# Hybrid diffusion layer on 8 cores: four modulation vectors computed as single rows in quarters of the TensorE array, then spread over the token rows

## The chip, the cores and the metric

The kernel runs on the 8 cores of one Trainium2 chip (two dies of four cores, cores 0 to 3 and 4 to 7). Each core computes 64 of the 512 output tokens. The metric is the time of the slowest core in device microseconds (us). The cores don't wait for each other inside the kernel.

## What is computed

One layer of a diffusion backbone. Six vectors of 1024 numbers ("modulation") come from one conditioning vector `c` and a weight of 1024 x 6144; two of them shift and scale the layer's input, and the four late ones (gate of the mixer, shift, scale and gate of the feed-forward part) are used only after the mixer:

```
mx = (jax.nn.silu(c) @ ada_w[i] + ada_b[i]).reshape(bsz, N_MOD, 1, D_MODEL)
hx = modulate(rmsnorm(x, norm_mix[i]), mx[:, 0], mx[:, 1])
zx = hx @ w_in[i]
...                      # attention, S5 state space, Hyena convolution, three gates
x = x + mx[:, 2] * merge_branches(zx, (a_x, s_x, e_x), branches, w_out[i])
x = x + mx[:, 5] * swiglu(modulate(rmsnorm(x, norm_ffn[i]), mx[:, 3], mx[:, 4]),
                          ffn_w_gu[i], ffn_w_down[i])
return rmsnorm(x, final_norm)
```

Everything is fp32; TensorE multiplies either in fp32 or in two fp32r parts (`_hi`, `_lo`).

## The kernel before

The program is written out by hand for each engine, with semaphores between them. It has four phases, separated by `phase_end(k)`, at which PE, ACT and DVE wait for one another.

- Phase 1: input statistics, the first two modulation vectors, the input projection. Phase 2: attention. Phase 3: the S5 state space. Phase 4: the Hyena convolution. After it the branch merge, the output projection and the feed-forward part (here "the tail").
- All large weights come through SP's queue in 1 MB pieces (`plain_chunk`), in an order that is computed once. Up to the tail there are five slots, `plain0` to `plain4`; a piece's transfer is issued when the piece before it in its slot has been used (`close(...)` of its last matmul).
- `ada(v, b)` computes late vector v into PSUM bank b: 8 steps over k of two matmuls, the stationary operand being `silx`, silu(c) repeated in 64 equal columns, so that all 64 token rows hold the same result. The two halves of the 1024 columns go to the upper and the lower 64 partitions (`folded`, L570). Vectors 1 and 2 are computed near the end of phase 3, vectors 0 and 3 in the passes it=0 and it=2 of phase 4.
- `ada_out(v, b)` on DVE adds the bias and puts the result into `mxF[:, v, :]`, 128 partitions (two halves of 64 token rows) x 512.
- Behind vectors 1 and 2 stand in PE's program the matmuls "Y" (L954), the S5 read-out. Y waits for the states, which DVE (`steps`) and POOL (`psteps`) compute.
- A pass it of phase 4, on the four engines: DVE makes four products j (`tmp`, L1600), ACT rounds each (`y_hi`, L1177), POOL takes the rest (`y_lo`, L2165), and PE then runs the back transform "c". Beside it PE computes the filter spectrum of the next pass (`filter_spectrum`, L563 to L565), which waits for POOL's `y_lo` of the taps (`hsl`). `ada` stands in front of `filter_spectrum` there. Before "c" can start DVE also has to write `nyl`.
- The first two modulation vectors are computed at the start in the quarter form already: `silc` has 32 columns, of which two (c and c_ctx) are not zero, and four matmuls of 32 columns (L622) take the four quarters of the columns.
- `cst` (L1184, first transfer of ACT's queue) holds all constants, 128 x 1149 numbers.

Of the kernel before, what the change touches and what calls it, by code (L numbers as in the profile page):

```python
# [26 lines left out]
P = 128  # L27
HP = P // 2
# [36 lines left out]
PI = 3.1415925  # L65


C_WIDTHS = [("ID", P), ("GS", 4), ("GCOS", 4), ("GSIN", 4), ("GSINN", 4), ("ALT", P), ("ALTROW", P), ("ALTOWN", P), ("E9", 9), ("FOLD", HP),
            ("PAIR", P), ("SWAP", ROPE), ("ORDER", 2 * NCH), ("EDGE", TH), ("ROPE", 2 * 16), ("VC1", 59), ("VC2", 36), ("VC3", 3)]
C_AT = {}  # L70
C_N = 0
# [18 lines left out]
def build(nc, a, out):  # L90
# [3 lines left out]
    with ctx:  # L94
# [38 lines left out]
        ident = const("ID")  # L133
        vc1, vc2, vc3 = const("VC1"), const("VC2"), const("VC3", 64)
        silc = r("silc", [P, KD, 32])
        silx = r("silx", [P, KD, HP])
        modx = r("modx", [P, 16])
        modc = r("modc", [P, 16])
        amix = r("amix", [P, 2, KD])
# [378 lines left out]
        def _(pe):  # L518
# [66 lines left out]
            def gate(j, b):  # L585
                own_product(b, ("gate", j), lambda k: ho[:, k, 1:TO + 1], KD)

            def ada(v, b):
                own_product(b, ("ada", v), lambda k: silx[:, k, :], KD)

            def branch(j, b):
                own_product(b, ("branch", j), lambda k: bT[j % 2][:, k, :], 4)
# [21 lines left out]
            close(pe.matmul(bank(5, TA - T), ones[:, :], dg[:, T:TA], start=True, stop=True), "ss", "R")  # L614


            pe.wait_ge(s["silu"], 2)
            open_(2, "ada")
            for k in range(KD):
                c, w = plain_chunk()  # L620
# [321 lines left out]
            signal_spectra(0)  # L942
            ada(1, 0)
            ada(2, 4)

            pe.wait_ge(s["steps"], 1)
            pe.wait_ge(s["psteps"], 1)
# [72 lines left out]
            for it, (half_, o) in enumerate(CONVS):  # L1020
                y_hi, y_lo = ybuf[it % 2]
                open_(4, ("Ny", it))
                close(nyquist(filters(it)[3], 0), "hy", ("Gn", it))
                if o == 0:
                    pe.wait_ge(s["ul0"], half_ + 1)
                else:
                    pe.wait_ge(s["utl"], 2 * (half_ + 1))
                if it:
                    signal_spectra(it, (lambda j: taps(it + 1, j)) if it < 3 else lambda j: None)
                close(nyquist(signal(half_)[1], HC), "hy", ("Un", it))  # L1030
                mark(("Un", it))
                if it == 2:
                    mark(None)
                if it in (0, 2):
                    ada((0, 3)[it // 2], 5)
                if it + 1 < len(CONVS):
                    for j in range(4):
                        filter_spectrum(it + 1, j)
                else:
                    gate(2, 5)  # L1040
                pe.wait_ge(s["ytl"], 4 * (it + 1))
                pe.wait_ge(s["nyq"], it + 1)
                if o == 0:

                    if half_ == 0:
                        pe.wait_ge(s["iv"], 2)
                    for t in range(2):
                        b = 6 + t
                        open_(b, ("c", it, t))
                        ts = slice(t * P, (t + 1) * P)  # L1050
                        for sign in range(2):
                            for j in range(4):
                                i = (j // 2 + sign) % 2
                                mm3(bank(b, HC, sign * HC), (iv_hi[:, i, j, ts], iv_lo[:, i, j, ts]),
                                    tuple(y[:, j, i * HC:(i + 1) * HC] for y in (y_hi, y_lo)), j == 0, j == 3 and sign == 0)
                        pe.matmul(bank(b, HC, HC), alt_row[:, :], nyh[:, :], start=False, stop=False)
                        close(pe.matmul(bank(b, HC, HC), alt_row[:, :], nyl[:, :], start=False, stop=True),
                              "hy", ("c", it, t))
                else:

                    if half_ == 0:
                        pe.wait_ge(s["ofl"], 1)
                    open_(6, ("c", it))
                    for j in range(4):
                        for x in range(2):
                            for y in (y_hi, y_lo):
                                pe.matmul(bank(6, HC), own_ft[:, j, x, :], y[:, j, x * HC:(x + 1) * HC],
                                          start=(j == 0 and x == 0 and y is y_hi), stop=False)
                    pe.matmul(bank(6, HC), alt_own[:, :], nyh[:, :], start=False, stop=False)
                    close(pe.matmul(bank(6, HC), alt_own[:, :], nyl[:, :], start=False, stop=True),  # L1070
                          "hy", ("c", it))

                    pe.wait_ge(s["ys"], half_ + 1)
                    open_(7, ("e", half_))
                    for i in range(2):
                        ins = pe.matmul(bank(7, TO, i * TO), ysum[:, i * P:(i + 1) * P], const("FOLD"), start=True, stop=True)
                    close(ins, "hy", ("e", half_))
                mark(("c", it) if o else ("c", it, 1))
# [62 lines left out]
        def _(act):  # L1141
# [4 lines left out]
            def after():  # L1146

                if not settled[0]:
                    act.drain()
                settled[0] = False  # L1150
                return act
# [37 lines left out]
            act.wait_ge(s["zero"], 1)  # L1189
            cs = vc1[:, VOFF["c"]:VOFF["c"] + 2 * KD].rearrange("p (x k) -> p k x", x=2)  # L1190
            after().activation(silc[:, :, 0:2], cs, ACT.Silu).then_inc(s["silu"], 1)
            after().activation(silx[:, :, :], cs[:, :, 0:1].to_broadcast([P, KD, HP]), ACT.Silu).then_inc(s["silu"], 1)

            for i in range(KD // 2):
                act.wait_ge(ld[f"part{i}"], 16)
# [196 lines left out]
            def table(o, x, name, which):  # L1392
                act.wait_ge(ld[which], 32)
                copy(o[:, :, :, :], x[:, :, :, :]).then_inc(s[name], 1)

            def chunk_weights(q):
                for part in range(2):
                    for d in range(2):
                        b = 2 + d
                        wait(act, ends[("WT", q, part, d)])  # L1400
                        copy(WT[:, part, 4 * d:4 * d + 4, :].rearrange("p a n -> p (a n)"), bank(b)).then_inc(bank_free[b], 1)
                        wait(act, taken[("WT", q, part, d)])
                        act.drain().then_inc(s["WT"], 1)
# [51 lines left out]
            unit_out(("branch", 0), tmp[0][:, :])  # L1455

            table(iv_hi, iv_in[0], "iv", "part2")
            act.wait_ge(s["psteps"], 1)
            load_filter(1)
            act.wait_ge(s["ul0"], 2)  # L1460
# [40 lines left out]
            for it, (half_, o) in enumerate(CONVS):  # L1501
                y_hi = ybuf[it % 2][0]
                for j in range(4):
                    if it in (1, 2) and j == 0:
                        taps_hi(it + 1, 0)
                        taps_hi(it + 1, 1)
                    act.wait_ge(s["yt"], 4 * it + j + 1)
                    copy(y_hi[:, j, :], tmp[j % 2][:, :]).then_inc(s["yth"], 1)
                    if it == 0 and j:
                        filter_out(1, j - 1)  # L1510
                if it < 3:
                    for j in range(3 if it == 0 else 0, 4):
                        filter_out(it + 1, j)
# [836 lines left out]
def _constants(core, vectors):  # L2350
# [19 lines left out]
    put("ALT", np.tile(sign[:, None], (1, P)))  # L2370
    put("ALTROW", np.tile(sign[None, :], (P, 1)))
    put("ALTOWN", np.tile(sign[None, :] * (np.arange(P) < TO), (P, 1)))
    put("E9", np.tile(np.arange(9.0), (P, 1)))
    put("FOLD", np.tile(np.eye(HP), (2, 1)))
    put("PAIR", np.tile(np.eye(HP), (2, 2)))
# [111 lines left out]
```

## Time and profile before

| | |
|---|---|
| time, median of 3 runs | 656.62 us (654.87 to 657.94) |
| the profiled execution | 653.76 us, span of its slowest core 651.9 us |
| PE busy | 504.4 us (77%) |
| DVE busy | 340.9 us (52%) |
| ACT, POOL busy | 189.0 us, 172.1 us |
| HBM read | 111.83 MB, 172 GB/s over the span |

PE is TensorE's matmuls, PEld its weight loads, DVE VectorE, ACT ScalarE, POOL GpSimd, SP the engine whose queue issues the weight transfers. A name with "q" (SPq, ACTq, DVEq) is an engine's sequencer. "<-" in brackets names what an engine waited for. An fp32 matmul shows in the trace as two records: a group of "x48" is 24 instructions. PEclk is the granted TensorE clock as a share of 2.4 GHz.

### The profile page before, as it was taken

What the parts mean: (1) busy time and instruction counts of PE and PEld (TensorE: products, weight loads), DVE (VectorE), ACT (ScalarE), POOL (GpSimd) and SP (SyncE); (2) the same over time, 40 slices, a digit from 0 to 9 for tenths busy, and PEclk for the clock granted to TensorE, in tenths of its full rate; (3) what the DMA queues carried; (4) which work ended last, traced back from release to release, by engine and by line L of the source; (5) the groups of instructions that cost most, each with busy time, mean ns of one, the idle gap of its engine ahead of it and who ended that gap; (6) DMA issues with size and microseconds to landing.
All of it is one profiled execution on the core that took longest, in us unless ns stands there. A gap on an engine that the chain in (4) does not pass through costs nothing.

```text
span 651.9 us, 7885 instructions; the slowest of 8 cores (645.2 to 651.9 us)
## 1 busy us (share of the span) xinstructions
PE 504.4 (77%) x2737; PEld 326.4 (50%) x2737; DVE 340.9 (52%) x631; ACT 189.0 (29%) x276; POOL 172.1 (26%) x244
## 2 busy tenths in 40 slices
PE   1762999778997847878889688789589587599863
PEld 1612887666575314466543365378575573233311
DVE  1689731545375434349899644884858863200101
ACT  3436222423342534265750111231131310200200
POOL 0009980000001880077684011321302311000000
PEclk9985999877999868979978757778679778889998
DMA  8999129201820310213699935270111999999991
GB/s 247 339 335 301 45 59 132 65 2 36 251 88 20 122 64 1 81 67 83 245 276 297 315 109 194 67 256 1 65 65 51 310 315 322 349 338 332 331 358 68
DMA packets 39299, 114.17 MB, mean 175 GB/s; under 512 B 2329, under 2 KB 13209, under 8 KB 35676
## 3 DMA queue, kind: packets, MB, share of 16 engines
q1 hardware_dynamic: 35168, 102.64, 49.4%
q10 hardware_dynamic: 4092, 11.02, 6.7%
q8 instruction: 22, 0.36, 0.2%
q14 instruction: 17, 0.14, 0.1%
HBM read 111.83 MB, written 0.26 MB: 172 GB/s over the span
## 4 chain that ended last, share of the span: by engine, by line
PE 45%; DVE 27%; DMA 10%; ACT 6%; issue 5%; SPq 3%; ACTq 1%; DVEq 1%; POOL 1%; POOLq 0%
PE PS L570 11%; DVE tmp L1600 6%; PE PS L563 6%; PE PS L564 5%; PE PS L565 5%; DMA first_plain<-in_ada_w 5%; DVE sz L1600 4%; DMA late_plain<-in_ffn_w_down 3%; SPq L2343 2%; DVE tw L1600 2%; PE PS L984 2%; DMA uch<-us 2%; PE PS L706 2%; DVE sw L1943 1%; PE PS L790 1%
## 5 line engine op out<-in xcount | busy, mean ns | idle before, releaser
L2165 POOL TENSOR_TENSOR y_lo<-tw,y_hi 128x1024 fp32r<-128x1024 f32 x8 | 19.0, 2370 | 109.7 <-ACT y_hi L1177 109.7
L570 PE MATMUL PS<-late_plain,mT 128*64 128x512 f32 (+1 forms) x184 | 39.3, 587 | 1.7 <-ACTq L1549 1.7
L563 PE MATMUL PS<-h_hi,whi 128*128 128x512 f32 x80 | 33.9, 424 | 6.6 <-DVE wlo L1603 6.6
L570 PE MATMUL PS<-plain,silx 128*64 128x512 f32 x128 | 33.6, 682 | 3.5 <-DMA plain<-in_ada_w 3.5
L1603 DVE TENSOR_TENSOR wlo<-raw,whi 128x1024 fp32r<-128x1024 f32 (+1 forms) x14 | 18.2, 1303 | 31.3 <-ACT whi L1170 30.4
L564 PE MATMUL PS<-h_lo,whi 128*128 128x512 f32 x80 | 32.9, 412 | 0.0
L565 PE MATMUL PS<-h_hi,wlo 128*128 128x512 f32 x80 | 32.6, 407 | 0.0
L2165 POOL TENSOR_TENSOR y_lo<-tmp,y_hi 128x512 fp32r<-128x512 f32 x16 | 20.4, 1278 | 41.0 <-ACT y_hi L1177 41.0
L2236 POOL MEMSET cbd<- 128x2048 f32 x1 | 1.8, 1804 | 111.1 <-DVEq L1616 111.1
L1600 DVE TENSOR_TENSOR tmp<-tmp 128x256 f32<-128x256 f32 (+1 forms) x42 | 26.8, 639 | 3.7 <-DVE tmp L1600 0.5
L563 PE MATMUL PS<-y_hi,fw_hi 128*128 128x256 f32 x64 | 20.9, 326 | 7.5 <-POOL y_lo L2165 7.5
L570 PEld LDWEIGHTS PS<-late_plain,mT 128*64 128x64 f32 x184 | 13.3, 142 | 26.6 <-issue 23.5
L1600 DVE TENSOR_TENSOR tmp<-PS,Gs 128x512 f32<-128x512 f32 x32 | 22.1, 692 | 5.9 <-PE PS L565 3.2
L1600 DVE TENSOR_TENSOR tw<-PS,plain 128x512 f32<-128x512 f32 x16 | 11.1, 692 | 26.5 <-PE PS L987 25.8
L1600 DVE TENSOR_TENSOR gF<-PS,gF 128x512 f32<-128x512 f32 (+1 forms) x3 | 1.9, 648 | 42.5 <-PE PS L570 42.0
L606 PE MATMUL PS<-ones,sqc 128*128 128x1 f32 x56 | 12.3, 353 | 14.6 <-DVE sqc L1600 14.6
L563 PE MATMUL PS<-whi,h_hi 128*128 128x512 f32 x32 | 13.5, 422 | 12.3 <-issue 12.3
L1170 ACT ACTIVATE whi<-raw 128x1024 fp32r<-128x1024 f32 (+1 forms) x14 | 14.2, 1014 | 30.3 <-DMA raw<-in_w_in 27.4
L1177 ACT ACTIVATE y_hi<-tmp 128x512 fp32r<-128x512 f32 x16 | 10.1, 630 | 43.0 <-DVE tmp L1600 43.0
L1177 ACT ACTIVATE y_hi<-tw 128x1024 fp32r<-128x1024 f32 x8 | 8.5, 1057 | 47.2 <-DVEq L2021 47.1
L570 PEld LDWEIGHTS PS<-plain,silx 128*64 128x64 f32 x128 | 9.7, 153 | 24.8 <-issue 18.6
L1600 DVE TENSOR_TENSOR tmp<-PS,mxF 128x512 f32<-128x512 f32 x2 | 1.4, 692 | 38.5 <-PE PS L570 38.5
(437 smaller groups left out, 1364.5 us busy)
## 6 DMA issues: line engine op xcount, KB each, us to landing
plain<-in_ada_w SPq DMA_DIRECT2D x21, 1024.0 KB, 11.6
plain<-in_w_in SPq DMA_DIRECT2D x15, 1024.0 KB, 16.4
late_plain<-in_ffn_w_gu SPq DMA_DIRECT2D x13, 1024.0 KB, 22.6
raw<-in_w_in SPq DMA_DIRECT2D x12, 512.0 KB, 6.0
late_plain<-in_ffn_w_down SPq DMA_DIRECT2D x6, 1024.0 KB, 23.9
plain<-in_ffn_w_down SPq DMA_DIRECT2D x5, 1024.0 KB, 23.3
late_plain<-in_ffn_w_gu SPq DMA_DIRECT2D x6, 768.0 KB, 23.4
plain<-in_window SPq DMA_DIRECT2D x4, 1024.0 KB, 12.3
```

What stands on the lines that cost most here:

```text
L563: pe.matmul(o, w[0], x[0], start=first, stop=False)
L564: pe.matmul(o, w[0], x[1], start=False, stop=False)
L565: return pe.matmul(o, w[1], x[0], start=False, stop=last)
L570: ins = pe.matmul(PS[half(hf), 512 * b:512 * b + n], x, w[hf], start=first, stop=last)
L706: ins = pe.matmul(bank(b, 2 * NCH, 2 * NCH * j), uch2[:, 2 * i + j].rearrange("c s m -> c (s m)"), const("ORDER", NCH), start=True, stop=True)
L984: pe.matmul(bank(5, HC), x[:, f0:f0 + P], w[0], start=True, stop=(t > 0))
L1170: after().activation(whi[i][:, 0:kt * n], raw[i][:, 0:kt * n], ACT.Copy).then_inc(s_hi, 1)
L1177: return after().activation(o, i, ACT.Copy)
L1600: return after().tensor_tensor(o, x, y, op)
L1603: return after().tensor_tensor(o, x, hi_.bitcast(F32), ALU.subtract)
L2165: return pool.tensor_tensor(o, x, y, op)
L2343: sp.dma_start(plain_ap(c), plain[c][0]).then_inc(plain_in[slot_of[c]], 16)
```

## The change

`ada` now computes one row instead of 64 equal ones: `silc` (32 columns) is stationary, and four matmuls of 256 columns each take a quarter of the 1024 columns into the quarters of PSUM's partitions. ACT copies this bank (128 x 256) to `arow`. `ada_spread` then makes the 64 token rows of it with a selecting matrix `SEL`: two fp32 matmuls over the whole array, 256 columns each. `ada_out` stays as it was. `silx` is gone with the ScalarE instruction that made it; `cst` grows by 256 columns.

```diff
-C_WIDTHS = [("ID", P), ..., ("E9", 9), ("FOLD", HP),
+C_WIDTHS = [("ID", P), ..., ("E9", 9), ("SEL", 2 * P), ("FOLD", HP),
...
-        silx = r("silx", [P, KD, HP])
+        arow = r("arow", [P, T // 2])
...
             def ada(v, b):
-                own_product(b, ("ada", v), lambda k: silx[:, k, :], KD)
+                open_(b, ("row", v))
+                for k in range(KD):
+                    if k % 2 == 0:
+                        c, w = plain_chunk()
+                    for g in range(4):
+                        n = T // 2
+                        ins = pe.matmul(PS[32 * g:32 * g + 32, 512 * b:512 * b + n], silc[:, k, :],
+                                        w[:, k % 2, g * n:(g + 1) * n], start=(k == 0), stop=(k == KD - 1))
+                    if k % 2:
+                        close(ins, "own", ("plain", c))
+                ends["row", v] = ends["plain", c]
+
+            def ada_spread(v, b, count):
+                pe.wait_ge(s["arow"], count)
+                open_(b, ("ada", v))
+                for i in range(2):
+                    ins = pe.matmul(bank(b, T // 2, i * (T // 2)), const("SEL")[:, i * P:(i + 1) * P], arow[:, :],
+                                    start=True, stop=True)
+                close(ins, "own", ("ada", v))
...
             ada(1, 0)
             ada(2, 4)
+            ada_spread(1, 0, 2)
+            ada_spread(2, 4, 3)
...
                 else:
                     gate(2, 5)
+                if it in (0, 2):
+                    ada_spread((0, 3)[it // 2], 5, 4 + it // 2)
                 pe.wait_ge(s["ytl"], 4 * (it + 1))
...
-            after().activation(silx[:, :, :], cs[:, :, 0:1].to_broadcast([P, KD, HP]), ACT.Silu).then_inc(s["silu"], 1)
...
+            def ada_row(v, b):
+                wait(act, ends["row", v])
+                if v == 2:
+                    wait(act, ends["ada", 1])
+                copy(arow[:, :], bank(b, T // 2)).then_inc(bank_free[b], 1)
+                wait(act, taken["row", v])
+                act.drain().then_inc(s["arow"], 1)
...
             table(iv_hi, iv_in[0], "iv", "part2")
+            ada_row(1, 0)
+            ada_row(2, 4)
             act.wait_ge(s["psteps"], 1)
             load_filter(1)
...
+                    if (it, j) == (0, 0):
+                        ada_row(0, 5)
                     act.wait_ge(s["yt"], 4 * it + j + 1)
                     copy(y_hi[:, j, :], tmp[j % 2][:, :]).then_inc(s["yth"], 1)
...
+                    if (it, j) == (2, 1):
+                        ada_row(3, 5)
```

How PE's program changes at the end of phase 3. These are the rows before from the last two weight pieces of vector 2 (`plain_76`, `plain_77`) to Y and the first row of phase 4; x3 is three more of the same instruction:

```order
769 L570 MATMUL PS<-plain_76,silx 64x512 [waits plain_in0]
770 L570 MATMUL PS<-plain_76,silx 64x512 x3
771 L570 MATMUL PS<-plain_77,silx 64x512 [waits plain_in1]
772 L570 MATMUL PS<-plain_77,silx 64x512 x3
773 L954 MATMUL PS<-bu,cbd 32x64 [waits bank_free1,s_psteps,s_steps]
774 L954 MATMUL PS<-bu,cbd 32x64 x63
775 L984 MATMUL PS<-w_0_191,hidn 128x256 [waits bank_free5,in_w3_0,phase]
```

And the same place now (L975 is Y, L606 the spreading matmuls):

```order
769 L596 MATMUL PS<-plain_76,silc 32x256 [waits plain_in0]
770 L596 MATMUL PS<-plain_76,silc 32x256 x7
771 L596 MATMUL PS<-plain_77,silc 32x256 [waits plain_in1]
772 L596 MATMUL PS<-plain_77,silc 32x256 x7
773 L606 MATMUL PS<-arow,cst 128x256 [waits bank_free0,s_arow]
774 L606 MATMUL PS<-arow,cst 128x256
775 L606 MATMUL PS<-arow,cst 128x256 [waits bank_free4,s_arow]
776 L606 MATMUL PS<-arow,cst 128x256
777 L975 MATMUL PS<-bu,cbd 32x64 [waits bank_free1,s_psteps,s_steps]
778 L975 MATMUL PS<-bu,cbd 32x64 x63
```

Twice as many matmuls of half the columns use each piece, and between the last piece and Y stand two spreads, of which the second waits for ACT.

On ACT, at the start of pass it=0, before (`y_hi_200` is the rounded product, `tmp` DVE's product):

```order
223 L1177 ACTIVATE y_hi_202<-tw_198 128x4x256 [waits s_hs]
224 L1177 ACTIVATE y_hi_200<-tmp_59 128x512 [waits s_yt]
225 L1177 ACTIVATE y_hi_200<-tmp_60 128x512 [waits s_yt]
226 L1485 ACTIVATE Gs<-PS,cst 128x512 [waits s_yt,pe_hy]
227 L1177 ACTIVATE y_hi_200<-tmp_59 128x512 [waits s_yt]
```

and now:

```order
224 L1200 ACTIVATE y_hi_202<-tw_198 128x4x256 [waits s_hs]
225 L1200 ACTIVATE arow<-PS 128x256 [waits pe_own]
226 L1200 ACTIVATE y_hi_200<-tmp_59 128x512 [waits bank_free5,s_yt]
227 L1200 ACTIVATE y_hi_200<-tmp_60 128x512 [waits s_yt]
228 L1517 ACTIVATE Gs<-PS,cst 128x512 [waits s_yt,pe_hy]
```

The copy of the row, which waits for PE's vector 0, has come in ahead of the first rounded product.

## Rows read from the trace of the kernel before

**Rows 1.** Span and mean granted TensorE clock of two cores.

```profile
core 0: 651.6 us, clock 0.836
...
core 3: 651.9 us, clock 0.859
```

**Rows 2.** DMA queue of the weights from 480 us on: packets, MB, share.

```profile
q1 hardware_dynamic: 10352, 45.35, 79.6%
```

**Rows 3.** Chain of work that ended last, tail: start us, us, what.

```profile
620.39 20.70 DMA late_plain<-in_ffn_w_down
```

**Rows 4.** SP's queue in order of time at 499 us: start us, us.

```profile
499.81 0.37 SPq L2343 DMA_DIRECT2D plain<-in_w_in  x1
```

**Rows 5.** PE in order of time, end of phase 3, core 3: start us, us.

```profile
344.16 12.83 PE L570 MATMUL PS<-plain,silx 128*64 128x512 f32 x48
358.61 2.33 PE L570 MATMUL PS<-plain,silx 128*64 128x512 f32 x8 [1.62 <-DMA plain<-in_ada_w]
362.80 2.33 PE L570 MATMUL PS<-plain,silx 128*64 128x512 f32 x8 [1.86 <-DMA plain<-in_ada_w]
366.26 3.77 PE L954 MATMUL PS<-bu,cbd 128*32 128x64 f32 x128 [1.13 <-DVEq L1959]
```

**Rows 6.** The same stretch on core 0.

```profile
361.88 2.33 PE L570 MATMUL PS<-plain,silx 128*64 128x512 f32 x8 [1.57 <-DMA plain<-in_ada_w]
364.14 3.76 PE L954 MATMUL PS<-bu,cbd 128*32 128x64 f32 x128
```

**Rows 7.** PE's weight loads at the start, the quarter form with 512 columns.

```profile
35.35 0.12 PEld L622 LDWEIGHTS PS<-plain,silc 128*32 128x32 f32 x4 [0.31 <-issue]
35.77 0.12 PEld L622 LDWEIGHTS PS<-plain,silc 128*32 128x32 f32 x4 [0.31 <-issue]
```

**Rows 8.** SP's queue, the pieces issued again behind vector 1.

```profile
346.53 4.57 SPq L2343 DMA_DIRECT2D plain<-in_ada_w  x3
```

**Rows 9.** Windows, core 3: PE, PEld, DVE, ACT, POOL busy, PEclk, DMA share, GB/s.

```profile
344.00:352.00 8.00, 8.00 (x32) 2.54 (x33) 7.55 (x22) 0.00 (x0) 6.21 (x12) 0.81 0.82 258
```

**Rows 10.** PE transposing the first vectors, behind ACT's copy, at the start.

```profile
47.48 0.90 PE L629 MATMUL PS<-cst,tmp 128*128 128x128 f32 x3 [0.79 <-ACTq L1219]
```

**Rows 11.** PE in order of time, end of phase 3, core 6.

```profile
357.81 3.23 PE L570 MATMUL PS<-plain,silx 128*64 128x512 f32 x8 [2.23 <-DMA plain<-in_ada_w]
362.85 3.78 PE L954 MATMUL PS<-bu,cbd 128*32 128x64 f32 x128 [1.81 <-DVEq L1959]
```

**Rows 12.** Window of core 6 (columns as in rows 9).

```profile
360.00:364.00 4.00, 2.19 (x48) 1.16 (x47) 3.42 (x8) 0.00 (x0) 0.00 (x0) 0.50 1.02 317
```

**Rows 13.** All engines in order of time in pass it=0, core 3.

```profile
415.88 8.99 PE L570 MATMUL PS<-plain,silx 128*64 128x512 f32 x32
...
419.19 2.36 POOL L2165 TENSOR_TENSOR y_lo<-tw,y_hi 128x1024 fp32r<-128x1024 f32 x1 [6.78 <-ACT y_hi L1177]
...
422.43 0.63 ACT L1177 ACTIVATE y_hi<-tmp 128x512 fp32r<-128x512 f32 x1 [3.39 <-DVE tmp L1600]
...
425.35 1.46 DVE L1600 TENSOR_TENSOR tmp<-PS,Gs 128x512 f32<-128x512 f32 x2
...
428.30 1.46 DVE L1600 TENSOR_TENSOR tmp<-PS,Gs 128x512 f32<-128x512 f32 x2
...
433.48 0.41 DVE L1603 TENSOR_TENSOR nyl<-nyg,nyh 1x256 fp32r<-1x256 f32 x1
```

**Rows 14.** Chain of work that ended last, pass it=0.

```profile
415.95 8.92 PE PS L570 x32
```

**Rows 15.** The start of the same chain.

```profile
13.02 31.69 DMA first_plain<-in_ada_w
```

**Rows 16.** Window of the start (columns as in rows 9).

```profile
8.00:44.00 36.00, 22.51 (x116) 14.91 (x116) 22.55 (x57) 15.01 (x19) 0.00 (x0) 1.00 0.98 334
```

**Rows 17.** Two windows of phase 4 (columns as in rows 9).

```profile
440.00:444.00 4.00, 4.00 (x27) 3.57 (x26) 0.00 (x0) 0.60 (x1) 0.00 (x0) 0.81 0.00 0
488.00:492.00 4.00, 4.00 (x24) 3.01 (x22) 2.38 (x5) 0.00 (x0) 0.00 (x0) 1.00 0.08 34
```

More of the change, by code:

```diff
@@ L65 @@
 PI = 3.1415925
-C_WIDTHS = [("ID", P), ("GS", 4), ("GCOS", 4), ("GSIN", 4), ("GSINN", 4), ("ALT", P), ("ALTROW", P), ("ALTOWN", P), ("E9", 9), ("FOLD", HP),
+C_WIDTHS = [("ID", P), ("GS", 4), ("GCOS", 4), ("GSIN", 4), ("GSINN", 4), ("ALT", P), ("ALTROW", P), ("ALTOWN", P), ("E9", 9), ("SEL", 2 * P), ("FOLD", HP),
             ("PAIR", P), ("SWAP", ROPE), ("ORDER", 2 * NCH), ("EDGE", TH), ("ROPE", 2 * 16), ("VC1", 59), ("VC2", 36), ("VC3", 3)]
@@ L614, in _ @@
             close(pe.matmul(bank(5, TA - T), ones[:, :], dg[:, T:TA], start=True, stop=True), "ss", "R")
-            pe.wait_ge(s["silu"], 2)
+            pe.wait_ge(s["silu"], 1)
             open_(2, "ada")
@@ L2372, in _constants @@
     put("ALTOWN", np.tile(sign[None, :] * (np.arange(P) < TO), (P, 1)))
+    select = np.zeros((P, 2, 2, HP))
+    for i in range(2):
+        for hf in range(2):
+            select[32 * (2 * hf + i), i, hf] = 1.0
+    put("SEL", select.reshape(P, 2 * P))
     put("E9", np.tile(np.arange(9.0), (P, 1)))
```

## Prediction

> **What bounds the kernel now.** I read the spans of the cores first: two cores decide the time, core 3 with 651.9 us and core 0 with 651.6 [rows 1]. The page's PE share of 77% doesn't tell what ends last, so I went backwards from the end. The chain's tail waits 20.70 us for the last piece of the down projection [rows 3], and from 480 us on SP's queue moves 45.35 MB [rows 2], in a burst that starts at 499.81 [rows 4], when DVE has folded the last filter taps. From there to about 641 us the kernel is a transfer of those 45 MB: 320 GB/s over 141 us. What PE saves behind 499.81, vector 3 among it, cannot show. What counts is when the burst starts, so I looked at the three places before it that the change touches: the start, the end of phase 3 (vectors 1 and 2) and pass it=0 (vector 0).
>
> **Vectors 1 and 2: the matmuls.** Before, a piece costs PE 8 records; six pieces took 12.83 us [rows 5], 2.1 us each, and PEclk was 0.81 there [rows 9]. The quarter form is in this trace: four records of 32 columns, 512 wide, come every 0.42 us at clock 1.00 [rows 7], so the four quarters run side by side and their weight loads (0.12 us) are hidden. With 256 columns I take half of it, 0.21 us, which is still above the load. A k step has two such rounds, a piece four: 0.85 us at clock 1.00, 1.05 at 0.81, 1.7 at 0.50. Lower bound of this term: half of the old time, as worked out. Upper bound: the rounds don't shrink with the columns, and a piece costs what it costs now, 2.1 us. I take the lower one, since Y runs 128 records of 32 columns in 3.77 us [rows 5], 29 ns each, where the row form needs 53 to 107.
>
> The Trainium skill says the same of four column tiles (TensorE: Matmul & The Clock Gate, "Part 3: Packing small matmuls"): matmuls whose outputs start at different quarters of PSUM's partitions run concurrently.
>
> **What this saving meets.** In core 3 PE was through with vector 2 at 365.1 and then waited 1.13 us for DVE's states before Y [rows 5]. In core 0 it did not wait: Y came right behind vector 2, at 364.14 [rows 6]. The first gain is thus capped at almost nothing: Y cannot start earlier than DVE allows, 366.2 in core 3, and I take 364.1 for core 0. And the last two pieces wait for their transfer (1.62 and 1.86 us, the last till 362.80). What is new stands behind that last piece: its matmuls, spread 1, ACT's copy (which waits for spread 1), spread 2. A spread is two matmuls of 256 columns over the whole array. By the folded pairs (a k step of two matmuls, 512 wide and side by side, is 1.05 us at 0.81) one matmul of 512 columns is 1.05 us, one of 256 is 0.53, a spread 1.05; at clock 0.50 it is 1.7. ACT's copy with its signals: the same pattern for 512 columns kept PE idle for 0.79 us [rows 10]; 0.79 is the upper bound, half of it the lower, I take 0.6. So Y follows the landing by 1.05 + 1.05 + 0.6 + 1.05 = 3.75, with some 0.3 for fills and signals 4.05 us at clock 0.81; 6.0 us at clock 0.50. Before it was 2.3.
>
> The landing itself gets earlier. The three last pieces are issued from 346.53 on [rows 8], each when an earlier piece has been used; these issues now come 1.05, 2.1 and 3.15 us sooner. But the queue is nearly full there: the DMA share was 0.82 over these 8 us [rows 9], 1.4 us of spare time. Bounds: nothing and 3.15 us; I take 1.5. Core 3 then has its last piece at 361.3 and core 0 at 360.4.
>
> - Clock 0.81: core 3 is ready at 365.3 (no delay), core 0 at 364.4 (0.3 late).
> - Clock 0.50: 367.3 (1.1 late) and 366.4 (2.3 late).
>
> Which clock? PE now has about 1.05 us of work per 4.2 us of transfer, where it had 2.33. In core 6 the last piece took 3.23 instead of 2.33 us, behind a wait of 2.23 us [rows 11], and the granted clock of its next window was 0.50 [rows 12], that is 1.2 GHz. The new waits are longer than that. Y itself doesn't care: 3.78 us there, 3.77 at 0.81. I expect the half rate in most cores for at least part of it, and put the delay of the slowest core at 1.3 us, between 0.3 and 2.3.
>
> **The Trainium skill's rule against the change** (the same page, "Why this matters for your kernels"): avoid idle gaps of TensorE between bursts, or its clock falls back to half rate. Core 6 agrees. By it the delay is the 2.3 of the second line and not the 0.3 of the first.
>
> **Vector 0 in pass it=0.** PE was at it from 415.88 for 8.99 us. The new form takes about 4.6 (16 rounds of 0.26, the first ones slower), and ends near 420.5. The chain does show these 8.92 us as its own, with PE's spectra behind them and DVE released at 428.3 [rows 14]. I don't believe that link: DVE's products start at 425.35 and 428.30, 2.95 us apart as ACT's roundings of the products before are (422.43 and 425.35), and no row shows a wait in front of them [rows 13]. DVE runs through; PE's signal only fell into the same moment. Also the filter spectrum behind vector 0 waits for POOL's `y_lo`, 419.19 + 2.36 = 421.55, so PE could start it 3.2 us earlier at most. "c" waits for DVE's `nyl` at 433.89. Gain: 0; if the chain were right, 3.2. Loss: ACT's copy of the row stands ahead of the rounding at 422.43; with the row ready at 420.7 and 0.4 to 0.6 for the copy it is through at 421.3, 1.1 us before its turn. If the row took 8.99 us as before, ACT would be 3.1 us late here, and with it POOL and DVE's third product. The spread (1.05 to 1.7 us) goes into PE's idle time before "c", from about 428.1 to 433.9.
>
> **The start.** `cst` grows by 256 x 4 B x 128 = 131 kB, and the chain's first long piece is 31.69 us of waiting for transfers [rows 15], at 334 GB/s with a DMA share of 0.98 [rows 16]: 0.39 us later, on the path. The missing `silx` instruction gives nothing back, since ACT is not what is waited for up to there.
>
> **Sum.** 0.4 + 1.3 + 0 = 1.7 us later, on the profiled execution 653.76 + 1.7 = 655.5. The shown runs lie around 656.62, 2.9 us above it; on that median it is 658.3. A measurement of this kernel tells about 0.5% (3.3 us) from no change, so this is within it.
>
> **Rivals.**
>
> - The landing comes 3 us earlier or the clock holds, and Y is not delayed: 656.62 + 0.4 = 657.0. For it: core 3 has 1.13 us of slack. Against: core 0 has none.
> - The chain's link in pass it=0 is real, and 3.2 us come back: 658.3 - 3.2 = 655.1, or 653.8 without the delay at Y. Against it stand DVE's even steps.
> - The clock of 0.81 is lifted. It stood at 0.81 from 344 to 352 [rows 9] and still in 440 to 444, and at 1.00 in 488 to 492 [rows 17]. If the lighter form lets it rise in between, PE's full stretches on the path (434 to 456 and 476 to 488, 34 us) get shorter by at most 19%, 6.4 us; in these the weight loads are busy for 3.57 of 4.00 us [rows 17] and may hold them up, so I take half, 3.2: 658.3 - 3.2 = 655.1, with no delay at Y 653.8, and 650.6 at the far end. Against it: 0.81 was there when vector 1 began. The Trainium skill says (TensorE: Matmul & The Clock Gate, "Part 1: The HAM clock gate") that a current limiter takes a die to 13/16 of the clock when several of its cores run dense matmuls, and is not tripped by zero data; `silc` is mostly zeros. No run so far shows whether that matters.
> - Slower: the quarters don't shrink with their columns. The row of vector 0 then ends at 424.9, ACT holds the first rounded product back, 3.1 us on DVE's path; and at Y two spreads and a copy come on top of an unchanged end, 2.3 to 3.5 us: 656.62 + 0.4 + 3.1 + 2.5 = 662.6. It decides from about 6.3 us for a row on, the point at which ACT is late at 422.43. The half rate alone, drawn out into "c" and the passes behind it, would give 660 to 661.
>
> **How the numbers follow.** Forecast 0.42; no delay 0.20; link in it=0 real 0.10; clock lifted 0.08; slower 0.20 (the quarters 0.07, the half rate drawn out 0.13). Faster by over 0.5% (under 653.3) needs two of the good cases together or the clock: 0.12 with what I may have missed. Slower (over 659.9): 0.20. Same: 0.68. The forecast's own range is 656.8 to 659.8. The range for all, leaving out 2 in 10, is 654.0 to 661.0.
>
> **What would show it.** PE's rows of L596: a piece of 16 records in 1.05 us at 0.81, not 2.1. Y (L975) starting 0.3 to 2.3 us behind `steps`, with its wait now for ACT or PE's own spread, in the slowest core; granted clock 0.50 somewhere in 350 to 366. In pass it=0 the distance from DVE's first product to "c" unchanged at about 15 us, and PE idle before the filter spectrum. The burst of SP starting about 1.7 us later. Wrong would be: DVE's products starting earlier relative to pass it=0's taps, a PEclk of 1.00 in 400 to 480, or an end that doesn't follow SP's burst.

## The result and the profile after

| | before | changed |
|---|---|---|
| median of 10 runs each, same chip | 656.23 us | 660.89 us |
| ratio of the runs | 1 | 1.0063, 95% interval 1.0043 to 1.0082 |
| the profiled execution | 653.76 us | 663.25 us |

The changed kernel is slower by 0.63%, 4.1 us. I had forecast 1.7 us, and a slowdown of over 0.5% stood at 0.20; the 660.9 us lie above the forecast's own range (656.8 to 659.8) and 0.1 us inside the range for all. One execution of each kernel was in a slower state (677.49 and 673.45 us); both count in the medians and not in the ratio. A warning about the two pages first: the profile before is of an execution 2.5 us faster than that kernel's median, the one after of an execution 2.4 us slower than its own. Of the 9.5 us between them half is no effect. In what follows I compare stretches within one execution, not dates across two, and take means over all eight cores.

The cores of the changed kernel (span and mean granted clock); core 4 decides, against cores 3 and 0 in [rows 1]:

```profile
core 0: 649.3 us, clock 0.847
core 1: 653.1 us, clock 0.828
core 2: 654.2 us, clock 0.830
core 3: 655.4 us, clock 0.831
core 4: 661.4 us, clock 0.808
core 5: 660.0 us, clock 0.814
core 6: 653.4 us, clock 0.828
core 7: 656.7 us, clock 0.831
```

PE in order of time at the end of phase 3, core 7 (start us, us, engine, line, names, count, idle time before and its releaser). It answers to [rows 5, 6]:

```profile
345.05 4.41 PE L596 MATMUL PS<-plain,silc 128*32 128x256 f32 x64
350.23 1.26 PE L596 MATMUL PS<-plain,silc 128*32 128x256 f32 x16 [0.77 <-DMA plain<-in_ada_w]
354.27 1.93 PE L596 MATMUL PS<-plain,silc 128*32 128x256 f32 x16 [2.77 <-DMA plain<-in_ada_w]
357.88 1.94 PE L596 MATMUL PS<-plain,silc 128*32 128x256 f32 x16 [1.68 <-DMA plain<-in_ada_w]
361.46 1.94 PE L596 MATMUL PS<-plain,silc 128*32 128x256 f32 x16 [1.64 <-DMA plain<-in_ada_w]
363.33 2.08 PE L606 MATMUL PS<-arow,cst 128*128 128x256 f32 x4
366.08 2.05 PE L606 MATMUL PS<-arow,cst 128*128 128x256 f32 x4 [0.67 <-ACTq L1424]
368.06 3.79 PE L975 MATMUL PS<-bu,cbd 128*32 128x64 f32 x128
374.02 1.08 PE L1005 MATMUL PS<-w,hidn 64*128 64x256 f32 x2 [2.17 <-DVEq L1652]
```

Read it from the bottom. Y starts at 368.06 without a wait, straight behind spread 2; spread 2 waits 0.67 us for ACT's copy; spread 1 stands right behind the last piece, and that piece waited 1.64 us for its transfer. The four pieces of the first row took 1.1 us each (x64 in 4.41), the late ones 1.93. DVE had finished the states at 364.79, as its last row of `steps` in the same core says:

```profile
364.23 0.56 DVE L1636 TENSOR_TENSOR bu<-sz,bu 128x384 f32<-128x384 f32 x1
```

From the end of the states to Y pass 3.27 us. Where Y waits for nothing but DVE 0.10 to 0.11 us pass, so Y is 3.16 us late here. The windows of the same core (PE, PEld, DVE, ACT, POOL busy, PEclk, DMA share, GB/s) show why the pieces and the spreads grew; compare [rows 9]:

```profile
344.00:348.00 4.00, 4.00 (x57) 2.58 (x59) 3.79 (x11) 0.00 (x0) 3.45 (x7) 0.81 0.73 280
348.00:352.00 4.00, 2.72 (x40) 1.08 (x32) 3.86 (x9) 0.39 (x1) 3.56 (x6) 0.81 0.89 257
352.00:356.00 4.00, 1.73 (x16) 0.59 (x16) 3.83 (x8) 0.00 (x0) 0.65 (x2) 0.64 0.99 303
356.00:360.00 4.00, 2.14 (x20) 0.60 (x16) 3.83 (x10) 0.00 (x0) 0.00 (x0) 0.50 1.01 318
360.00:364.00 4.00, 2.54 (x18) 1.18 (x19) 3.83 (x10) 0.00 (x0) 0.00 (x0) 0.50 1.02 297
364.00:368.00 4.00, 3.33 (x8) 1.78 (x6) 2.13 (x4) 0.39 (x1) 0.00 (x0) 0.50 1.01 272
```

PE was full until 348, then worked 1.7 to 2.7 of 4 us, and the granted clock went from 0.81 to 0.50 (1.2 GHz) and stayed there for the two spreads.

Something I had not forecast stands in the chain of waits of the slowest core, core 4 (start us, us, what):

```profile
348.96 11.60 DMA plain<-in_ada_w
360.61 1.93 PE PS L596 x16
362.54 2.02 PE PS L606 x4
365.21 1.31 PE PS L606 x4
366.52 3.24 PE PS L975 x109
369.77 2.49 issue
```

The chain now runs through the landing, the last piece, both spreads and Y, and then through 2.49 us of "issue", time in which PE waited for nothing that the profile shows. PE in order of time in core 1 has it more clearly, inside Y:

```profile
366.97 3.32 PE L975 MATMUL PS<-bu,cbd 128*32 128x64 f32 x112
373.33 0.63 PE L975 MATMUL PS<-bu,cbd 128*32 128x64 f32 x16 [3.04 <-issue]
```

Four of eight cores show it (3.04, 1.61, 2.49 and 1.39 us in cores 1, 3, 4 and 6), each time ahead of Y's last 16 records. By its name the queue that PE's issuing could depend on is q8, the one of instructions. Core 1 from 370 to 371 us, and core 0, which has no such stretch, from 366 to 367:

```profile
q8 instruction: 1, 0.02, 7.8%
```

```profile
q8 instruction: 1, 0.02, 6.2%
```

In core 1 this packet came 3 to 4 us after Y's start (366.97), in core 0 1 to 2 us before it (367.96).

Pass it=0 and the late stretch, core 4. Vector 0's row, its spread and "c", to be read beside [rows 13]:

```profile
418.75 4.03 PE L596 MATMUL PS<-plain,silc 128*32 128x256 f32 x64
...
424.47 0.38 PE L563 MATMUL PS<-y_hi,fw_hi 128*128 128x256 f32 x1 [1.69 <-POOL y_lo L2201]
...
430.32 1.03 PE L606 MATMUL PS<-arow,cst 128*128 128x256 f32 x4
436.88 0.55 PE L563 MATMUL PS<-y_hi,iv_hi 128*128 128x256 f32 x1 [5.53 <-POOL y_lo L2201]
```

The row takes 4.03 instead of 8.99 us, and all of it turns into idle time: 1.69 us ahead of the filter spectrum, 5.53 ahead of "c". From vector 0's first matmul to "c" pass 18.2 us in the mean over the cores before and 18.1 after.

The tail of the changed kernel in core 4, the chain and one window:

```profile
557.09 10.88 PE PS L570 x32
576.11 47.94 PE PS L570 x192
628.13 24.51 PE PS L570 x88
```

```profile
640.00:650.00 10.00, 10.00 (x42) 3.07 (x39) 0.00 (x0) 0.00 (x0) 0.00 (x0) 0.81 0.00 0
```

Here PE and not the weight transfer sets the end: PE is full for 10 us while no DMA moves anything. In core 0 of the kernel before it is so in part already (DMA share 0.52 with PE full), and in core 0 of a second profile of that kernel nearly in full:

```profile
630.00:640.00 10.00, 10.00 (x40) 3.14 (x38) 0.00 (x0) 0.00 (x0) 0.00 (x0) 0.81 0.52 193
```

```profile
640.00:650.00 10.00, 9.75 (x38) 2.74 (x34) 0.15 (x1) 0.00 (x0) 0.00 (x0) 0.81 0.00 1
```

SP's burst starts at 501.1 us in the mean over the cores, where the two profiles of the kernel before have 496.7 and 498.3; counted from vector 1's first matmul, within the same execution, it comes after 156.6 us for 155.4 and 155.8. From the burst to the end pass 154.3 us, for 152.8 and 154.7. So in the mean over the cores what the traces show of the loss lies ahead of the burst.

### The profile page after: what moved, and what is told of

It is laid out like the page before. It is cut to its first block, busy times and chain, and to the rows that moved or that the text cites. A ratio compares the mean times of both kernels' runs of the same rounds, so it can differ in the third digit from the quotient of the medians.

```text
span 661.4 us, 8188 instructions; the slowest of 8 cores (649.3 to 661.4 us)
## 1 busy us (share of the span) xinstructions
PE 519.0 (78%) x2881; PEld 334.4 (51%) x2881; DVE 342.4 (52%) x631; ACT 189.8 (29%) x279; POOL 170.5 (26%) x244
## 4 chain that ended last, share of the span: by engine, by line
PE 56%; DVE 21%; DMA 7%; ACT 6%; issue 6%; SPq 1%; DVEq 1%; POOL 1%; ACTq 1%; POOLq 0%
PE PS L570 17%; DVE tmp L1636 7%; PE PS L563 6%; PE PS L564 6%; PE PS L565 6%; DMA first_plain<-in_ada_w 5%; DVE tw L1636 3%; PE PS L725 2%; DMA plain<-in_ada_w 2%; DVE sd L1636 2%; PE PS L1005 2%; PE PS L809 1%; PE PS L841 1%; SPq L2379 1%; DVEq L1624 1%
## 5 line engine op out<-in xcount | busy, mean ns | idle before, releaser
L570 PE MATMUL PS<-late_plain,mT 128*64 128x512 f32 (+1 forms) x184 | 49.5, 710 | 1.7 <-ACTq L1585 1.7
L563 PE MATMUL PS<-h_hi,whi 128*128 128x512 f32 x80 | 33.0, 413 | 6.6 <-DVE wlo L1639 6.6
L570 PEld LDWEIGHTS PS<-late_plain,mT 128*64 128x64 f32 x184 | 15.5, 167 | 34.3 <-issue 31.9
L563 PE MATMUL PS<-y_hi,fw_hi 128*128 128x256 f32 x64 | 20.3, 317 | 12.8 <-POOL y_lo L2201 12.8
L596 PE MATMUL PS<-plain,silc 128*32 128x256 f32 x256 | 19.0, 450 | 5.6 <-DMA plain<-in_ada_w 5.6
L570 PE MATMUL PS<-plain,ho 128*64 128x512 f32 x96 | 23.4, 643 | 0.0
L563 PE MATMUL PS<-whi,h_hi 128*128 128x512 f32 x32 | 13.6, 424 | 11.4 <-issue 11.4
L563 PEld LDWEIGHTS PS<-y_hi,fw_hi 128*128 128x128 f32 x64 | 13.5, 212 | 15.9 <-POOL y_lo L2201 14.9
```

Source lines behind the costliest of these rows:

```text
L563: pe.matmul(o, w[0], x[0], start=first, stop=False)
L570: ins = pe.matmul(PS[half(hf), 512 * b:512 * b + n], x, w[hf], start=first, stop=last)
L596: ins = pe.matmul(PS[32 * g:32 * g + 32, 512 * b:512 * b + n], silc[:, k, :], w[:, k % 2, g * n:(g + 1) * n], start=(k == 0), stop=(k == K ...
```

## The experiments

Theory A: the chain landing, last piece, spread 1, copy, spread 2, Y costs the time, at half clock above all. B: PE's instructions arrive late inside Y. C: vectors 0 and 3 cost something. D: the longer `cst` does. The ratio is that to the kernel before, measured beside it. "Delay" is Y's start behind the end of DVE's steps, less the 0.1 us that pass in any case, mean over eight cores (largest); "Y to taps" the distance from Y's first matmul to the first taps; "stall" the cores with an issue stretch inside Y.

| kernel | ratio, 95% interval | delay, us | Y to taps, us | stall |
|---|---|---|---|---|
| before, first profile | 1 | 0.0 (0.0) | 5.96 | 0 of 8 |
| before, again | 1.0008 (0.9982 to 1.0034) | 0.0 (0.1) | 5.96 | 0 |
| SEL only | 1.0000 (0.9976 to 1.0024) | 0.5 (2.7) | 5.96 | 0 |
| changed | 1.0063 (1.0043 to 1.0082) | 1.4 (3.2) | 7.13 | 4 |
| rows without SEL | 1.0063 (1.0020 to 1.0106) | 1.1 (2.6) | 7.03 | 4 |
| rows 1, 2 only | 1.0055 (1.0020 to 1.0089) | 1.3 (3.3) | 7.03 | 4 |
| rows 0, 3 only | 1.0046 (1.0021 to 1.0071) | 0.5 (1.9) | 5.95 | 0 |
| row 0 only | 1.0021 (0.9994 to 1.0048) | 0.2 (1.4) | 5.97 | 0 |
| row 3 only | 1.0017 (0.9993 to 1.0041) | 0.5 (2.0) | 5.96 | 0 |
| spread 2 behind Y | 1.0017 (0.9995 to 1.0039) | 0.1 (0.6) | 5.99 | 0 |
| same, rows 1, 2 only | 1.0013 (0.9987 to 1.0040) | 0.0 (0.0) | 5.99 | 0 |
| filled rows | 1.0014 (0.9989 to 1.0040) | 0.8 (2.4) | 5.97 | 0 |

**Rows 0 and 3 only.**

```diff
-            ada(1, 0)
-            ada(2, 4)
-            ada_spread(1, 0, 2)
-            ada_spread(2, 4, 3)
+            ada_old(1, 0)      # own_product with silc[:, k, 0:1].to_broadcast([P, HP])
+            ada_old(2, 4)
```

> Rows only for vectors 0 and 3; vectors 1 and 2 are again products of 64 equal columns (the stationary is silc's first column read 64 times, since silx has no room beside the new cst). Theory A, the delay at Y (two spreads and ACT's copy behind the last landing, partly at half clock), is the cost: Y starts at the end of DVE's steps as before (delay 0.0 in every core), and what is left is the 0.4 us of the longer cst: 656.6 to 657.2. Theory B, PE's instruction stream (an idle stretch of 1.4 to 3.0 us inside Y in half of the cores, since 36 more matmuls stand ahead of Y): Y's place in the stream is that of before, so no such stretch, same time. Theory C, the cost comes from vectors 0 and 3 or from the new constants: 660 to 661, and Y as before.

Measured: 1.0046. No stretch in any core, so B's first half holds. Y was on time in six cores and 1.7 and 1.9 us late in two, where the last old pieces came late. The time fits neither A nor B alone, which put it at 657; it speaks for C or D.

**Rows 1 and 2 only** (the two `ada` in the passes replaced by `ada_old`, their copies and spreads left out).

> Rows only for vectors 1 and 2; vectors 0 and 3 are again products of 64 equal columns. Theories A and B: the whole loss is here, 660 to 661, with Y 0.4 to 3.2 us behind DVE's steps (mean 1.4) and an idle stretch inside Y in some cores. Theory C: 656.6 to 657.5. If the saving at vector 0 did hide something, this kernel is even slower than the changed one, 662 or more.

Measured: 1.0055, with the delay, the clock of 0.50 and the stretch (1.6 to 2.2 us in four cores) of the changed kernel. The larger part of the loss is here; two halves of 0.46 and 0.55 for a whole of 0.63 left D and C open.

**Padding.** 36 matmuls of one column in the kernel before, 80 in the changed one:

```diff
+            for _ in range(36):
+                pe.matmul(bank(7, 1), ones[:, :], ones[:, 0:1], start=True, stop=True)
```

> The kernel before with 36 matmuls of one column more, which PE runs near 13 us, where it waits for the first plain piece anyway. Y then stands at the same place of PE's instruction stream as in the changed kernel. Theory B: a stretch of 1.4 to 3.0 us without a matmul, for which the profile shows no releaser, appears inside Y in about half of the cores, the first taps come 1 us later in the mean, and the time is 657 to 658. Theory A (only the delay at Y counts, and the stretch was chance): no such stretch, 656.2.

> The changed kernel with 80 matmuls of one column more near 13 us, where PE waits anyway; the place of the stream at which PE stood inside Y then falls about 24 instructions ahead of Y. Theory B: from Y's start to the first taps 5.95 us in every core (5.96 to 9.18 in the changed kernel), and the time 1 to 2 us below the changed kernel's 660.9 if that stretch lies where PE waits anyway. Theory A alone: the stretch is noise, 660.9 again. In both, Y stays 0.4 to 3.2 us behind DVE's steps.

Measured: 1.0162 (1.0105 to 1.0219) and 1.0476 (1.0450 to 1.0501). Both failed as experiments, since the padding was not hidden. PE with 36 of them, core 0:

```profile
33.84 15.36 PE L616 MATMUL PS<-ones 128*128 128x1 f32 x72
49.12 6.09 PE L624 MATMUL PS<-plain,silc 128*32 128x512 f32 x40
```

A record of a single column costs 0.21 us with 128 x 128 weights, 15 us in all (from 34 to 48 us the weight loads are busy for all 14), and the first vectors' matmuls then start at 49 us instead of being done by 47. Their times say nothing on B. Two things can be read. With 36 more matmuls ahead, Y had no stretch in any core: the place in the stream alone doesn't make it. With 80 more ahead of the changed kernel's it had none either, 5.94 to 5.99 us from Y to the taps in all eight cores, as B had it, though Y was 1.8 us late in the mean and 3.1 at most: a late Y alone doesn't make it either.

**The kernel before once more, and the constants alone.**

> The kernel before, unchanged, for a second profile and for the spread between executions. Its first profile was of an execution of 653.76 us, 2.5 us below its own median, while that of the changed kernel was 2.4 us above its median, so distances between these two pages overstate the change. If that is so, the vectors 1 and 2 begin about 1 us later here than in the first profile (342.3 instead of 341.3, mean over the cores), with no edit. Time 656.2 to 657.2.

Measured: 1.0008. The first row of vector 1 stood at 341.3 in the first profile and at 342.5 here, with no edit: the 1.2 us are spread between executions, as I had suspected.

```diff
+            ("SEL", 2 * P),          # in C_WIDTHS, filled and not used
-        silx = r("silx", [P, KD, HP])
-                own_product(b, ("ada", v), lambda k: silx[:, k, :], KD)
+                own_product(b, ("ada", v), lambda k: silc[:, k, 0:1].to_broadcast([P, HP]), KD)
```

> The kernel before with the 256 columns of SEL in cst, which nothing reads, and without silx (the products read silc's first column 64 times; the memory has no room for both). No rows, no spreads. Theory D, that what the two halves (rows 0 and 3 alone +0.46%, rows 1 and 2 alone +0.55%, both +0.63%) have in common is the longer constants: +0.3 to +0.5%, 658.5 to 660. My estimate of 131 kB at 334 GB/s: +0.4 us, 656.6 to 657.6, and what the halves lost was lost at their own places.

Measured: 1.0000 (0.9976 to 1.0024), where D had 0.3 to 0.5%. D is out.

**Rows without SEL.**

```diff
-                    ins = pe.matmul(bank(b, T // 2, i * (T // 2)), const("SEL")[:, i * P:(i + 1) * P], arow[:, :], ...)
+                    for hf in range(2):
+                        at = HP * hf + 32 * i
+                        ins = pe.matmul(PS[half(hf), ...], ident[:, at:at + 1].to_broadcast([P, HP]), arow[:, :], ...)
```

> The changed kernel without SEL in the constants: a spread reads one column of the identity 64 times for each half of the array (four matmuls of 64 columns side by side in pairs, the form of the old products, instead of two of 128). cst has its old length. Theory D: 1.5 to 3 us come back against the changed kernel's 660.9, to 658 to 659.4. By my estimate of the constants: 0.4 us, 660.5. Y stays 0.4 to 3.2 us behind DVE's steps in both.

Measured: 1.0063, the changed kernel's ratio, though with a wide interval (1.0020 to 1.0106): nothing for D again. Something else can be read in it. The four stretches stand ahead of Y's last 24 records here, and ahead of its last 16 in the changed kernel and with rows 1 and 2 only. This kernel has four more matmuls (8 records) in its two spreads, ahead of Y. So the stretch keeps its place in PE's stream of instructions, as B has it.

**Spread 2 behind Y.**

```diff
             ada(1, 0)
-            ada(2, 4)
             ada_spread(1, 0, 2)
-            ada_spread(2, 4, 3)
+            ada(2, 4)
             ...
             close(ins, "s5", "Y")
+            ada_spread(2, 4, 3)
```

> As the one before (no SEL), and spread 1 now stands between the rows of vectors 1 and 2, spread 2 behind Y, with DVE's addition of vector 2 behind yT. Behind the last landing stand only the last piece's 16 matmuls. Theory A (the delay at Y reaches the end): Y starts with DVE's steps in all cores but those whose piece lands late, the first taps come 1.0 to 1.5 us sooner, and the time falls by as much against the kernel without SEL: 657 to 658.5. Rival: the delay at Y is made good later by slack, time as without SEL. The stretch inside Y stays, since the same matmuls but two stand ahead of it.

Measured: 1.0017. PE of core 7, to be held against the same core of the changed kernel above:

```profile
355.99 1.30 PE L596 MATMUL PS<-plain,silc 128*32 128x256 f32 x16 [1.92 <-DMA plain<-in_ada_w]
362.57 3.79 PE L976 MATMUL PS<-bu,cbd 128*32 128x64 f32 x128 [5.28 <-DVEq L1997]
366.29 1.65 PE L608 MATMUL PS<-arow,cst 128*64 128x256 f32 x8
368.55 0.81 PE L1007 MATMUL PS<-w,hidn 64*128 64x256 f32 x2 [0.61 <-DVEq L1654]
```

Y waits for DVE again (in seven cores; in core 4, whose last piece came late, it is 0.6 us late), the spread lies in the time in which DVE reads Y, and the taps follow. The clock fell to 0.50 here too:

```profile
360.00:364.00 4.00, 1.43 (x52) 1.43 (x56) 3.42 (x8) 0.00 (x0) 0.00 (x0) 0.50 1.04 295
```

So the half clock by itself costs nothing that shows here; it costs where it lengthens something that is waited for. The intervals of this kernel and of the one without SEL overlap (0.9995 to 1.0039 and 1.0020 to 1.0106), so this pair alone doesn't settle what the order costs. And the stretch is gone from all cores, against my expectation, with nearly the same matmuls ahead of Y.

**The same with rows 1 and 2 only.**

> Rows only for vectors 1 and 2, with spread 2 behind Y and no SEL; vectors 0 and 3 are the old products (silc's first column read 64 times). The kernel with spread 2 behind Y and all four rows stood at +0.17% [-0.05, 0.39]. Theory A+B (all that the change costs is the chain in front of Y and the stretch inside it): 0 to +0.1% against the kernel before, first taps 6.0 us behind Y in nearly all cores. Theory C' (vectors 0 and 3 cost something too, as rows 0 and 3 alone at +0.46% said): this kernel is even with the one before or faster, and 0.2% or more better than with all four rows; then one of the next two is slower by 0.3% or more.

Measured: 1.0013, the first taps 6.0 us behind Y in every core. Vectors 0 and 3 in the new form or the old make no difference beside 1.0017.

**Row 3 only, row 0 only.**

> Only vector 3 by a row and a spread, no SEL. My step 'what PE saves behind the burst cannot show' gives 0.0%. If PE sets the end of the late stretch in cores at clock 0.81, as the changed kernel's profile suggests, up to 4.5 us of PE work are taken off: -0.3%. Theory C', the vector 3 form costs: +0.3% or more.

> Only vector 0 by a row and a spread, no SEL. My step for pass it=0 (DVE runs through, PE's saving is idle time): 0.0%, with 'c' 18.2 us behind vector 0's first matmul, as in all profiles so far. Theory C': +0.3% or more.

Measured: 1.0017 and 1.0021; both intervals hold 1. Neither gains, neither shows a loss of its own. With vector 0's row "c" comes 18.2 us behind its first matmul, as before.

**Filled rows.**

```diff
+            open_(1, "Y")
-            ada(1, 0)
-            ada(2, 4)
+            ada(1, 0, KD)
+            ada(2, 4, KD - 2)        # and in ada(v, b, fill):
+                    if k < fill:
+                        for g in range(4):
+                            ins = pe.matmul(PS[32 * g:32 * g + 32, 512:512 + n], silc[:, k, :],
+                                            w[:, k % 2, g * n:(g + 1) * n], start=True, stop=True)
```

(`open_(1, "Y")` is moved up here from behind the spreads.)

> The changed kernel with every row matmul of vectors 1 and 2, but for the last piece, run a second time into Y's bank, where Y overwrites it. PE then has its old load per piece (2.1 us at 0.81), and the last piece, the two spreads and the copy are as in the changed kernel. Theory A with the half clock: the granted clock stays at 0.81 to the last landing in more cores, spreads take 1.3 instead of 2.08 us, and Y's mean delay falls from 1.4 to 0.5 us or less: +0.2 to +0.4% where the changed kernel has +0.63%. If the clock doesn't matter, or the landing itself comes later by the slower use of the pieces: Y's delay as in the changed kernel, +0.6% or more. The stretch inside Y also tells B: 56 more matmuls move its place ahead of Y, so Y to first taps should be 6.0 us in all cores.

Measured: 1.0014 (0.9989 to 1.0040), below the 0.2 to 0.4% that I expected. Core 7, end of phase 3 and one window:

```profile
361.78 1.26 PE L596 MATMUL PS<-plain,silc 128*32 128x256 f32 x16 [0.28 <-DMA plain<-in_ada_w]
362.97 1.34 PE L610 MATMUL PS<-arow,cst 128*128 128x256 f32 x4
364.98 1.31 PE L610 MATMUL PS<-arow,cst 128*128 128x256 f32 x4 [0.67 <-ACTq L1428]
366.22 3.77 PE L979 MATMUL PS<-bu,cbd 128*32 128x64 f32 x128
```

```profile
360.00:364.00 4.00, 3.72 (x44) 1.80 (x36) 3.83 (x10) 0.00 (x0) 0.00 (x0) 0.81 1.04 308
```

With PE kept busy the clock stays at 0.81, and from the last piece's first matmul to Y pass 4.44 us, where the changed kernel needs 6.60 in the same core. Y's mean delay fell to 0.8 us, not to the 0.5 I expected: in cores 2 and 3 the clock dropped nonetheless (spreads of 2.08 and 1.52 us) and Y was 2.4 and 2.3 us late. The stretch is gone as well, Y to taps being 5.94 to 6.03 us, so this run doesn't tell what the clock costs from what the stretch costs.

## Why the prediction was right and wrong

The place was right, and so was the mechanism as far as it went: Y is delayed by the chain behind the last landing, partly at half clock. The size was not: 1.7 us forecast, 4.1 measured, for which a term was missing. By its steps:

- **The row form** (1.05 us a piece at 0.81, 1.7 at 0.50): measured 1.1 and 1.93. The quarters do run side by side, and the rival in which they don't is out. The Trainium skill (TensorE: Matmul & The Clock Gate, "Part 3: Packing small matmuls") said so too.
- **The chain behind the landing** (4.05 us at 0.81, 6.0 at 0.50): measured 4.44 with the clock held (filled rows), 6.4 to 6.6 at 0.50. Both 0.4 to 0.6 short. The copy with its signals keeps PE idle for 0.67 us, for which I took 0.6; the spread is the term that was too small, 1.31 us at 0.81 and 2.08 at 0.50, for my 1.05 and 1.7.
- **The landing 1.5 us earlier**: counted from the first matmul of the branch product ahead of vector 1, the last piece started after 29.2 and 28.8 us in the two profiles of before, and after 27.4 to 27.9 in the three kernels with the full chain (means over the cores). That is 0.9 to 1.8 us earlier, and the forecast's term stands.
- **The delay of the slowest core, 1.3 us, between 0.3 and 2.3**: measured 0.4 to 3.2 over the cores, 1.4 in the mean. The mean is the forecast's; cores 5 and 7, with 3.2, lie above its upper bound. I had worked it out for two cores of one execution, and the device time takes the worst of eight. In core 4, which decided the profiled execution, the delay was 0.7 us and the stretch inside Y 2.49: the upper bound of the delay was mis-sized, and the larger part there is the term that the sum didn't have.
- **A term was missing**: the stretch inside Y, 1.4 to 3.0 us in 12 of the 24 cores of the three kernels with the full chain, 1.0 us in the mean, and in no core of the table's other nine profiles. "Y itself doesn't care" held for the clock only. The three kernels with the delay and the stretch in full are slower by 0.55 to 0.63%, the three that ease the chain by 0.13 to 0.17%, whose intervals all hold 1. By the means of each three (0.60 and 0.15%, each known to about 0.2), 3.0 of the 4.1 us, give or take 1.6, lie in front of and inside Y. The traces place less there: from vector 1's first matmul to SP's burst pass 156.6 to 157.4 us in the three with the full chain and 154.2 to 156.0 in the other nine, 1.7 us apart in the mean. How much of it is the delay and how much the stretch isn't shown, as no kernel without padding has a delay of over 1 us in the mean and no stretch. A delay of 0.5 in the mean goes with ratios from 1.0000 to 1.0046.
- **The half clock**: the forecast (0.50 somewhere in 350 to 366, in most cores) holds. The Trainium skill's warning about gaps between bursts (the same page, "Why this matters for your kernels") agrees with the windows, 0.81 to 0.50 when PE's load per piece halved. The experiments narrow it: with spread 2 behind Y the clock falls as well, and no loss shows.
- **Pass it=0, 0 us**: right. The chain's link [rows 14] was not real: 5 us less of PE work made "c" less than 0.1 us earlier, and row 0 alone gains nothing. POOL's `y_lo` is what "c" waits for.
- **The start, +0.4 us**: not seen. SEL alone gives 1.0000, and without SEL the changed kernel is no faster. The chain's first long piece ended at 44.71 before [rows 15] and at 44.41 in the changed kernel's core 4. It is below what the runs can tell.
- **"What PE saves behind 499.81 cannot show"**: the result holds (row 3 alone 1.0017), the reason only in part. I had read it in core 3, whose clock was 1.00 in the tail. At 0.81 PE is full to the end with the DMA idle, in the kernel before too. An end that doesn't follow SP's burst stood among my signs of being wrong, and in core 4, where 160.7 us pass from burst to end for 152.1 in core 3 before, it is seen. I read from it that the end follows PE's clock there and that this spreads the time of the slowest core (the second profile of before has spans of 647.8 to 658.5 us over its cores), but no run tries it.
- **The clock of 0.81 lifted**: its sign, a PEclk of 1.00 between 400 and 480, is seen in four cores of the changed kernel (0, 1, 4 and 5), but the second profile of the kernel before has it too, in cores 2 and 3, with no edit, and it gained nothing: core 4, which had it, was the slowest. As an effect of the change it is out; the mean granted clock of core 0 was 0.847 for 0.836, that of core 3 0.831 for 0.859 [rows 1], and over the eight cores it fell from 0.846 to 0.827.

What stays open. Rows 0 and 3 together gave 1.0046, each alone 1.0021 and 1.0017, and with spread 2 behind Y they cost nothing that shows. The interval of 1.0046 excludes 1, with a delay of 0.5 us and no stretch. Either it lies high by chance or there is a cost that I can't place. And the easing kernels still stand at 1.0013 to 1.0017, of which no interval excludes 1. No kernel here beats the one before: DVE's states bound Y in it, and PE's saving ahead of Y has nobody to go to.

## What to carry to other kernels

Halving an engine's work on pieces that it waits for gains nothing, and each step that the cheaper form adds behind the last landing is paid as far as no slack covers it, at the clock that the waiting leaves. Count what stands between the last transfer and the instruction that others wait for, and move out what they don't need: here the kernel with one spread behind Y and the other between the rows stood at 0.17% for 0.63. A slack read in one core is no slack: on eight cores the term belongs to the core whose piece lands last.

## What the runs showed of the hardware

- PE seems to have stood for its own instructions. In the three kernels with the full chain the stretch inside Y goes with the start of a q8 packet of 16 KB against Y's start: packet 1.9 to 3.8 us behind it, a stretch of 1.4 to 3.0 us (12 cores); packet 0.9 us behind it, 0.5 us more from Y to the taps (one core); packet 0.4 us behind it or ahead of it, none (11 cores). In all twelve PE went on 1.1 to 1.7 us behind the packet's end. With spread 2 behind Y the packet comes 1.0 to 6.4 us ahead of Y in all eight cores. With filled rows it comes 2.6 to 3.2 us behind Y in six cores and there is no stretch; 56 more matmuls stand ahead of Y there, and the place in the stream has moved. Counted from the start of spread 2, the packet of the three kernels with the full chain comes within 0.8 us in ten cores and 4.0 to 5.2 us behind it in fourteen; what sets off the request and what holds it up was not tried.
- A longer stretch of the same look stands near 60 us: 11.4 to 12.9 us in all cores of the changed kernel, and alike in the kernel before, at one place in its matmuls. With 36 more matmuls ahead it was 7.5 us, with 80 it stood near 90 us and was 12.2 to 14.9 us. It stands ahead of the same instruction in all of them, the first matmul of L563, however many records are put ahead, so it isn't tied to a place in the stream as the one inside Y is. It is larger than all that this change moved, and what it is was not tried.
- A matmul of a single fp32 column over the full array costs 0.21 us a record (72 in 15.36 us) at clock 1.00, not much less than the 0.26 of one of 256 columns (four records of a spread in 1.03 us, at the same clock). It is no cheap filler.
